# Expert layer: gates added to a cleared matrix in memory by indirect transfers, in place of one-hot products on TensorE

## The chip, the cores and the metric

The kernel runs on one core of a Trainium2 chip. Its time is the device time of one execution in microseconds (us); several executions give a median. The engines are named as in the profile: PE (TensorE, matrix products), DVE (VectorE), ACT (ScalarE), POOL (GpSimd, which here only issues transfers and a few fills), SP (SyncE, which issues transfers). Transfers between the chip's memory and the on-chip buffers run on 16 DMA engines.

## What is computed

A two-layer network over 512 tokens of width 1024: gated feed-forward layers, a dilated and a sparse attention, a hybrid mixer of a recurrence and convolutions, and at the end an expert layer with a final norm. The change is about the expert layer. It has 16,384 experts, each a row of `expert_u` and a row of `expert_v`; each token takes 8 heads x 16 experts:

```python
s = einsum("thpc,hpkc->thpk", q, sub_keys)      # two times 128 scores for each token and head
s1, i1 = top_k(s[:, :, 0], 16)
s2, i2 = top_k(s[:, :, 1], 16)
top_s, pos = top_k(all sums s1 + s2, 16)        # 16 of 256 pairs
idx = i1[...] * 128 + i2[...]                   # the expert's number
gate = softmax(top_s)
act = gelu(einsum("thkd,td->thk", expert_u[idx], x))
y = einsum("thk,thkd->td", gate * act, expert_v[idx])
```

## The kernel before

All weights stream through two slots of 128 x 2048 numbers (1 MB), called slabs. SP loads a slab into `raw`; ACT rounds it into `w_hi` (L104); DVE writes the rest, `w_lo` = `raw` - `w_hi` (L112, `split_lo`); PE makes each product of three (`x_hi`·`w_hi`, `x_lo`·`w_hi`, `x_hi`·`w_lo`: L124 to L126). A slot is free for the next load when DVE has split it, and PE can only use a slab that DVE has split. Each engine runs its own list of instructions strictly in order, so whatever stands ahead of a `split_lo` in DVE's list holds up PE.

The expert layer (`stage_peer`) treats the 512 tokens in two ways.

- The last 128 tokens (one per partition) go expert by expert: POOL gathers the row that each of the 128 tokens needs by one indirect transfer of 128 rows x 4 KB (`gather`, L2483), 128 such gathers of `peer_u` and 128 of `peer_v`; DVE takes a dot product of each gathered `peer_u` row with the token's input (`dot`, L2893) and later adds up the weighted `peer_v` rows (L2899).
- The first 384 tokens (three parts of 128, `TD` = 384) go densely: all 16,384 experts are multiplied with all 384 tokens, 64 slabs of `peer_u` ("key slabs", j = 0 to 63, `keys_of`), the activations go to memory (`act_dram`), and then 64 slabs of `peer_v` ("value slabs", `values`, L2566) with activation times gate (`products`, L2881) on the token side. For this the gates, 128 numbers a token, have to stand in a full matrix of 16,384 experts x 384 tokens (`gate_dram`, 25 MB).

The stage runs in three parts. In the **head part** DVE finds for head c = 0 to 7 the best experts (`best_of_each`, `best_of_pairs`, `names_and_gates`) while PE computes the first key slabs. At the end of `names_and_gates` of a head the expert numbers (`ph_names` for the last 128 tokens, L2855; `peer_sel` for all) and the gates (L2860) are there. In the **spread part**, key slabs j = 17 to 60, the gate matrix is made: for each token DVE builds one-hot matrices `ps_a` (first index, times gate) and `ps_b` (second index) (`one_hots`, L2870 and L2872; ACT makes every fourth `ps_a`, L2661 and L2667), PE multiplies them (`gate_tokens`, L2549: four tokens at a time, after each half of a key slab), ACT copies the result (L2674) and SP stores it (`store_gates`). Beside it POOL gathers `peer_u` rows and DVE takes three dot products a slab (`OPS_SPREAD`), with six row buffers (`WIDE`). Then come a few last key slabs and the **value part**, in which POOL loads activations (`load_act`) and gates (`load_gates`) and gathers the `peer_v` rows.

Of the kernel before, what the change touches and what calls it, by code (L numbers as in the profile page):

```python
# [17 lines left out]
F32 = mybir.dt.float32  # L18
# [7 lines left out]
P = 128  # L26
# [408 lines left out]
def stage_ffn(k, name, norm, gate, d=None, ada_base=None):  # L435
# [7 lines left out]
    with ExitStack() as ctx:  # L443
# [7 lines left out]
        silu_ready, prod_ready, hid_hi, hid_lo, y_ready = signals(  # L451
            k, ctx, "ffn_", ("silu", "prod", "hid_hi", "hid_lo", "y")).values()
# [14 lines left out]
        if ada:  # L467
            @blk.gpsimd
            def _(gp):
                ada.load_c(gp, d)  # L470
                with gp.Fori(0, 3) as i:
                    for m in range(2 * KT):
                        ada.load(gp, d, i, m)

# [1806 lines left out]
STEPS = 22  # L2281
# [3 lines left out]
SPREAD_AT = 17  # L2285
LAST_AT = SPREAD_AT + 40
TAIL_AT = LAST_AT + 4

# [3 lines left out]
ROWS = 4  # L2292
OPS_SPREAD = 3
WIDE = 6
N_WIDE = 40 * OPS_SPREAD
OPS_TAIL = (4, 4)
N_OPS = 2 * P

# [19 lines left out]
def stage_peer(k, d, norm, out):  # L2318
# [3 lines left out]
    NG = TD // 32  # L2322
# [3 lines left out]
    with ExitStack() as ctx:  # L2326
# [7 lines left out]
        rows, x_tok = sb("ph_rows", [P, ROWS, D]), sb("ph_x", [P, D])  # L2334
        names, dots, wts = sb("ph_names", [P, P], U32), sb("ph_dots", [P, P]), sb("ph_w", [P, P])
        acc = bank(k, 6, D)
        h_tok = sb("px_h", [P, NB, D])
        fin = sb("px_fin", [P, 3, P])[:, :, 0:NB]
# [15 lines left out]
        with ExitStack() as part:  # L2354
            sb = into(part)
            g = sb("ps_g", [P, 2, P, 32])
            st = sb("ps_t", [P, 3, TD])
            a, b = sb("ps_a", [P, 4, 4, P]), sb("ps_b", [P, 4, 4, P])
            minus_i, minus_g, dist = sb("ps_mi", [P, TD]), sb("ps_mg", [P, TD]), sb("ps_dist", [P, P])
        with ExitStack() as part:  # L2360
            sb = into(part)
            ai = sb("px_ai", [P, 2, 2, TD])
            gt = sb("px_g", [P, 2, NG, 4, 32])
            pd = sb("px_pd", [P, 2, TD])
            gh, gl = sb("px_gh", [P, 2, 2, TD], F32R), sb("px_gl", [P, 2, 2, TD], F32R)
            sq, ot, gain = sb("px_sq", [P, D]), sb("px_o", [P, 2, D]), sb("px_gain", [P, D])

        s = signals(k, ctx, "px_", (
            "const", "i16", "qc", "smm", "sc", "ch", "sub", "ex", "u", "ug", "chained", "tr", "st", "ab", "dist", "act_a", "mm",
            "g", "ht", "htc", "prod", "hi", "lo", "y", "sum", "sq", "mean", "std", "rinv", "o", "out0", "out1",  # L2370
            "act_out", "act_free", "g_out", "g_free", "names", "row_used", "ht3", "htc3", "x_tok", "acc", "gelu", "w", "gain"))
        row_in = list(signals(k, ctx, "px_", [f"row{j}" for j in range(ROWS)]).values())
        wide_in = list(signals(k, ctx, "px_", [f"wide{j}" for j in range(WIDE)]).values())

        def row_of(n):

            if n >= N_WIDE:
                return rows[:, (n - N_WIDE) % ROWS, :]
            return rows[:, n % WIDE, :] if n % WIDE < ROWS else h_tok[:, n % WIDE - ROWS, :]

        def row_signal(n):
            return row_in[(n - N_WIDE) % ROWS] if n >= N_WIDE else wide_in[n % WIDE]
# [3 lines left out]

        def spread_steps(eng, body, last):

            with eng.Fori(0, 5) as i:
                for n in range(8):  # L2390
                    body(i, n)
            for n in range(4):
                last(n)
# [24 lines left out]
        def store_gates(sp, m):  # L2418
            sp.wait_ge(s["g"], 8 * m + 8 + 4)
            sp.dma_start(k.g_dram[m], g[:, m % 2].rearrange("p i t -> p (i t)")).then_inc(s["g_out"], 16)  # L2420

        def free_gates(sp, m):
            sp.wait_ge(s["g_out"], 16 * m + 16)
            sp.sem_inc(s["g_free"], 1)

        @blk.sync
        def _(sp):
            sp.dma_start(keys[:], d["keys"]).then_inc(s["const"], 16)
            sp.dma_start(iota[:], d["iota"]).then_inc(s["const"], 16)
            sp.dma_start(x_tok[:], d["ffn_rows"]).then_inc(s["const"], 16)  # L2430
            sp.sem_inc(s["act_free"], 2)
            sp.sem_inc(s["g_free"], 2)
            keys_at = {slab_of_keys(j): j for j in range(N_U)}
            for m in range(2, AT_V + 64):
                load_slab(k, sp, 0, f + m)
                j = keys_at.get(m - 3)
                if j is not None:
                    if j > 0:
                        free_act(sp, j - 1)
                    if SPREAD_AT < j < TAIL_AT and (j - SPREAD_AT) % 4 == 0:  # L2440
                        free_gates(sp, (j - SPREAD_AT) // 4 - 1)
                    store_act(sp, j)
                    if j < LAST_AT and (j - SPREAD_AT) % 4 == 3 and j > SPREAD_AT:
                        store_gates(sp, (j - SPREAD_AT) // 4)
                    if LAST_AT <= j < TAIL_AT and (j - LAST_AT) % 2:
                        store_gates(sp, 10 + (j - LAST_AT) // 2)
                        free_gates(sp, 10 + (j - LAST_AT) // 2)
# [13 lines left out]
        def _(gp):  # L2461
# [8 lines left out]
            def load_gates(m):  # L2470
                if m >= 2:
                    gp.wait_ge(s["prod"], 4 * m - 4)
                gp.dma_start(gt[:, m % 2].rearrange("p g i t -> p g (i t)"),
                             k.g_dram[:, :, 128 * m:128 * m + 128].rearrange("g p n -> p g n")).then_inc(g_in[m % 2], 16)

            def gather(count):

                for n in range(asked[0], min(asked[0] + count, N_OPS)):
                    if n >= N_WIDE + ROWS:
                        gp.wait_ge(s["row_used"], n - ROWS + 1)  # L2480
                    elif n >= WIDE:
                        gp.wait_ge(s["row_used"], n - WIDE + 1)
                    gp.indirect_dma_start(row_of(n), None, d["peer_u" if n < P else "peer_v"],  # L2483
                                          bass.IndirectOffsetOnAxis(names[:, n % P:n % P + 1], 0)).then_inc(row_signal(n), 16)
# [11 lines left out]
            gather(OPS_TAIL[1])  # L2496
# [46 lines left out]
        def gate_tokens(pe, i, q):  # L2543

            pe.wait_ge(s["ab"], 16 * i + q + 1)
            pe.wait_ge(s["act_a"], 16 * i + q + 2)
            pe.wait_ge(s["g"], 16 * i + q + 1)
# [3 lines left out]
            last.then_inc(s["mm"], 1)  # L2551

# [22 lines left out]
        def _(pe):  # L2575
            pe.sem_inc(s["ug"], 4)
            pe.sem_inc(s["mm"], 4)
            norm_start(k, pe, f)
            query(pe, 0, 0, f)
            pe.wait_ge(s["const"], 48)  # L2580
# [15 lines left out]
            pe.wait_ge(s["chained"], 1)  # L2596
            pe.wait_ge(s["htc3"], 1)
            for j in range(3):
                for r in range(NBD):
                    last = nc.tensor.transpose(bank(k, 4 + j, P, r * P), sel[:, r, j, :], k.ident[:])  # L2600
                last.then_inc(s["tr"], 1)

            def step(i, n):
                keys_of(pe, 4 * i, SPREAD_AT + n, 4 * i, f + 8 + SPREAD_AT + n, lambda half: gate_tokens(pe, i, 2 * n + half))

            def last_step(n):
                def between(half):
                    for q in range(2):
                        gate_tokens(pe, 5, 4 * n + 2 * half + q)
                keys_of(pe, 0, LAST_AT + n, 0, f + 8 + LAST_AT + n, between)  # L2610
            spread_steps(pe, step, last_step)
            for half in range(2):
                keys_of(pe, 0, TAIL_AT + half, 0, f + 8 + TAIL_AT + half)
                for r in range(NBD):
                    if half == 0:
                        pe.wait_ge(s["g"], 4 * (TD // 16) + 4)
                    else:
                        pe.wait_ge(s["htc"], r + 1)
# [12 lines left out]
        def _(act):  # L2631
# [27 lines left out]
            def distance(i, q):  # L2659
                act.wait_ge(s["act_a"], 16 * i + q + 1)  # L2660
                A(dist[:], iota[:], ACT.Abs, bias=minus_i[:, bass.ds(64 * i + 4 * q + 3, 1)]).then_inc(s["dist"], 1)  # L2661

            def own_token(i, q):
                at = bass.ds(64 * i + 4 * q + 3, 1)
                act.wait_ge(s["mm"], 16 * i + q + 1)
                act.wait_ge(s["dist"], 16 * i + q + 1)
                A(a[:, q % 4, 3, :], dist[:], ACT.Relu, scale=minus_g[:, at], bias=st[:, 2, at]).then_inc(s["act_a"], 1)  # L2667

            def gates_out(i, q):
                act.wait_ge(s["mm"], 16 * i + q + 5)  # L2670
                if q % 8 == 0:
                    act.wait_ge(s["g_free"], 2 * i + q // 8 + 1)
                dst = g[:, q // 8, :, 4 * (q % 8):4 * (q % 8) + 4].rearrange("p i t -> p t i")
                A(dst, bank(k, 4 + q % 4).rearrange("p (t i) -> p t i", t=4), ACT.Copy).then_inc(s["g"], 1)  # L2674

# [9 lines left out]
            act.sem_inc(s["g"], 4)  # L2685
# [20 lines left out]
            for j in range(3):  # L2706
                act.wait_ge(s["tr"], j + 1)
                A(st[:, j, :], bank(k, 4 + j, TD), ACT.Copy).then_inc(s["st"], 1)
            A(minus_g[:], bank(k, 6, TD), ACT.Copy, scale=-1.0).then_inc(s["st"], 1)
# [519 lines left out]
```

## Time and profile before

| | us |
|---|---|
| median of 2 runs | 4015.4 (4013.42 to 4017.38) |
| span of the profiled execution | 4013.5 |
| head part, from the first head's gates to the last's (2769 to 2990) | 221 |
| spread part and last key slabs (2993 to 3474) | 481 |
| value part (3474 to 3972) | 498 |

Busy over the whole span: PE 3869.2 us (96%), DVE 2602.8 (65%), ACT 1598.1 (40%), POOL 556.3 (14%). The profile shows one execution; in it an engine's busy time, its waits and who ended them are given by line of the kernel. "PEclk" is the granted clock of TensorE as a share of its full 2.4 GHz. A span on POOL is the time in which it makes up the transfer, not that in which the transfer runs; "to landing" is the time from issue until the data has arrived.

### The profile page before, as it was taken

What the parts mean: (1) busy time and instruction counts of PE and PEld (TensorE: products, weight loads), DVE (VectorE), ACT (ScalarE), POOL (GpSimd) and SP (SyncE); (2) the same over time, 40 slices, a digit from 0 to 9 for tenths busy, and PEclk for the clock granted to TensorE, in tenths of its full rate; (3) what the DMA queues carried; (4) which work ended last, traced back from release to release, by engine and by line L of the source; (5) the groups of instructions that cost most, each with busy time, mean ns of one, the idle gap of its engine ahead of it and who ended that gap; (6) DMA issues with size and microseconds to landing.
All of it is one profiled execution on the core that took longest, in us unless ns stands there. A gap on an engine that the chain in (4) does not pass through costs nothing. (4 is left out here: it accounts for less than half of the span.)

```text
span 4013.5 us, 54684 instructions
## 1 busy us (share of the span) xinstructions
PE 3869.2 (96%) x19575; PEld 3241.7 (81%) x19575; DVE 2602.8 (65%) x4763; ACT 1598.1 (40%) x2237; POOL 556.3 (14%) x565
## 2 busy tenths in 40 slices
PE   7999999999999989998999999999999999999998
PEld 6888786887888878886668887668889999988886
DVE  6642776766663466427854324768998888687887
ACT  3222335335322232225863222543346666533333
POOL 1100000000110011000000000000015555233332
PEclk9999999999999989998999999989999999999999
DMA  7632321322662256323012222113349999899997
GB/s 285 228 130 94 135 98 45 112 89 79 221 224 95 109 178 226 131 89 93 1 64 95 94 100 89 64 42 117 118 170 342 350 351 348 308 353 353 352 357 271
DMA packets 140839, 702.11 MB, mean 175 GB/s; under 512 B 18791, under 2 KB 20166, under 8 KB 95182
## 3 DMA queue, kind: packets, MB, share of 16 engines
q1 hardware_dynamic: 66734, 424.29, 29.2%
q0 software_dynamic: 73952, 275.81, 19.1%
q8 instruction: 92, 1.51, 0.2%
q14 instruction: 61, 0.50, 0.0%
HBM read 637.06 MB, written 59.80 MB: 174 GB/s over the span
## 5 line engine op out<-in xcount | busy, mean ns | idle before, releaser
L112 DVE TENSOR_TENSOR w_lo<-raw,w_hi 128x2048 fp32r<-128x2048 f32 x331 | 758.5, 2292 | 700.1 <-ACT w_hi L104 697.9
L124 PE MATMUL ps<-x_hi,w_hi 128*128 128x512 f32 (+1 forms) x2768 | 1032.3, 373 | 20.4 <-DVE w_lo L112 16.0
L125 PE MATMUL ps<-x_lo,w_hi 128*128 128x512 f32 (+1 forms) x2768 | 1022.7, 369 | 0.0
L126 PE MATMUL ps<-x_hi,w_lo 128*128 128x512 f32 (+1 forms) x2768 | 1022.2, 369 | 0.0
L104 ACT ACTIVATE w_hi<-raw 128x2048 fp32r<-128x2048 f32 x331 | 632.5, 1911 | 650.0 <-PE ps L126 421.4
L124 PEld LDWEIGHTS ps<-x_hi,w_hi 128*128 128x128 f32 x2768 | 521.0, 188 | 94.6 <-issue 17.4
L125 PEld LDWEIGHTS ps<-x_lo,w_hi 128*128 128x128 f32 x2768 | 521.1, 188 | 68.3
L126 PEld LDWEIGHTS ps<-x_hi,w_lo 128*128 128x128 f32 x2768 | 520.7, 188 | 67.7
L2483 POOL DMA_INDIRECT ph_rows<-in_peer_u,ph_names x88 | 156.8, 1782 | 1201.5 <-DVE ph_names L2855 981.5
L2566 PE MATMUL ps<-w_hi,px_gh 128*128 128x512 f32 x768 | 299.0, 389 | 2.0 <-issue 1.6
L2566 PE MATMUL ps<-w_lo,px_gh 128*128 128x512 f32 x768 | 298.8, 389 | 0.0
L2566 PE MATMUL ps<-w_hi,px_gl 128*128 128x512 f32 x768 | 298.8, 389 | 0.0
L480 ACT ACTIVATE silu<-ps 128x512 f32<-128x512 f32 x88 | 52.6, 598 | 560.1 <-PE ps L126 559.0
L124 PE MATMUL ps<-hid_hi,w_hi 128*128 (+1 forms) x704 | 273.9, 389 | 0.0
L126 PE MATMUL ps<-hid_hi,w_lo 128*128 (+1 forms) x704 | 273.9, 389 | 0.0
L125 PE MATMUL ps<-hid_lo,w_hi 128*128 (+1 forms) x704 | 273.9, 389 | 0.0
L133 PE MATMUL ps<-w_hi,x_hi 128*128 128x512 f32 (+1 forms) x672 | 257.2, 383 | 7.1 <-DVE w_lo L112 4.8
L134 PE MATMUL ps<-w_lo,x_hi 128*128 128x512 f32 (+1 forms) x672 | 255.7, 380 | 0.0
L135 PE MATMUL ps<-w_hi,x_lo 128*128 128x512 f32 (+1 forms) x672 | 255.6, 380 | 0.0
L510 DVE TENSOR_TENSOR silu<-silu,ps 128x512 f32<-128x512 f32 x88 | 60.4, 687 | 285.9 <-ACT silu L480 285.9
L184 DVE SCALAR_TENSOR_TENSOR ada_ring<-ada_ring,ps 128x1024 f32<-128x1024 f32 x160 | 187.7, 1215 | 19.6 <-DMA ada_ring<-in_w_ada 13.5
L2566 PEld LDWEIGHTS ps<-w_hi,px_gh 128*128 128x128 f32 x768 | 144.2, 188 | 32.6 <-issue 1.9
(432 smaller groups left out, 5661.6 us busy)
## 6 DMA issues: line engine op xcount, KB each, us to landing
raw<-in_slabs SPq DMA_DIRECT2D x331, 1024.0 KB, 4.9
ada_ring<-in_w_ada POOLq DMA_DIRECT2D x160, 512.0 KB, 5.6
act_dram<-px_act SPq DMA_DIRECT2D x64, 384.0 KB, 6.6
gate_dram<-ps_g SPq DMA_DIRECT2D x12, 2048.0 KB, 11.6
px_g<-gate_dram POOLq DMA_DIRECT2D x32, 768.0 KB, 8.1
px_ai<-act_dram POOLq DMA_DIRECT2D x64, 384.0 KB, 6.5
h_dram<-h SPq DMA_DIRECT2D x2, 2048.0 KB
h<-h_dram SPq DMA_DIRECT2D x2, 2048.0 KB, 8.2
```

Of the source, the lines that this page charges most:

```text
L104: k.nc.scalar.activation(k.whi[:, c % 2, :], k.raw[:, c % 2, :], ACT.Copy).then_inc(k.hi_in, 1)
L112: nc.vector.tensor_tensor(k.wlo[:, c % 2, :], k.raw[:, c % 2, :], k.whi[:, c % 2, :].bitcast(F32), ALU.subtract).then_inc(k.raw_free, 1)
L124: mm(out, hi, rhs_hi, start=start, stop=False)
L125: mm(out, hi, rhs_lo, start=False, stop=False)
L126: return mm(out, lo, rhs_hi, start=False, stop=stop)
L133: mm(out, x_hi, hi, start=start, stop=False)
L134: mm(out, x_hi, lo, start=False, stop=False)
L135: return mm(out, x_lo, hi, start=False, stop=stop)
L184: ve.scalar_tensor_tensor(slot, slot, 1.0, self.c, ALU.mult, ALU.mult, accum_out=k.mod[:, bass.ds(16 * i + m + 8 * self.base, 1)]).then_in ...
L510: nc.vector.tensor_tensor(sil[:, c % 2, :], sil[:, c % 2, :], bank(k, 2 + c % 2), ALU.mult).then_inc(prod_ready, 1)
L2483: gp.indirect_dma_start(row_of(n), None, d["peer_u" if n < P else "peer_v"], bass.IndirectOffsetOnAxis(names[:, n % P:n % P + 1], 0)).then ...
L2566: last = nc.tensor.matmul(bank(k, 2 * r + dh), x, w[:, slot, at:at + T], start=first and half == 0 and n == 0, stop=final and half == 1 an ...
```

## The change

The one-hot products are gone: `one_hots`, `gate_tokens`, ACT's part and the stores. In their place:

- A gate matrix `gate_dram` of one number per row (expert x 384 + token) is cleared in the feed-forward layer ahead of the mixer (`ffn11`): POOL fills a tile with zeros and stores it 32 times, each store after the one before has landed.
- In `names_and_gates` DVE computes for each head the row numbers (`ph_spots`, 3 parts x 16 columns) with two more instructions.
- POOL adds the gates by indirect transfers with an addition at the destination (`spread`): one for each head, part and choice, 8 x 3 x 16 = 384, each of 128 single numbers (one per token). A head's additions wait for that head's gates, and for each part until the head before's additions of that part have landed (two heads may have chosen the same expert). All 384 (`SPOTS_FIRST`) stand ahead of the first gather; none are left for between the gathers (`SPOTS_STEP` = 0).
- The dot products are spread over key slabs j = 17 to 62, two or three a slab (`dot_ops`), with eight row buffers (`ROWS`) in place of six and four. `load_gates` reads the new layout; the first one comes after all `peer_u` gathers and the first eight `peer_v` gathers, and after all additions have landed.

The first lines of the diff stand in `stage_ffn` and run for `ffn11` only.

```diff
+            def _(gp):
+                nc.gpsimd.memset(zero[:], 0.0).then_inc(zero_set, 1)
...
+                for m in range(N_CLEAR):
+                    if m >= 1:
+                        gp.wait_ge(k.zeroed, 16 * m)
+                    gp.dma_start(whole[:, m * CLEAR:(m + 1) * CLEAR], zero[:]).then_inc(k.zeroed, 16)
...
+SPOTS_FIRST = HEADS * NBD * 16
+SPOTS_STEP = 0
+def dot_ops(j):
+    return 0 if j < DOTS_AT else 2 + (36 * (j - DOTS_AT + 1) // 46 - 36 * (j - DOTS_AT) // 46) if j < 63 else 0
...
+                for c, r, n in spot_list[spotted[0]:spotted[0] + count]:
+                    if n == 16 * c:
+                        if r == 0:
+                            gp.wait_ge(s["ch"], STEPS * (c + 3))
+                        if c > 0:
+                            gp.wait_ge(spread_in[r], 16 * 16 * c)
+                    gp.indirect_dma_start(k.g_dram, bass.IndirectOffsetOnAxis(spots[:, r, n:n + 1], 0),
+                                          sel[:, r, 2, n:n + 1], None, compute_op=ALU.add).then_inc(spread_in[r], 16)
+                    spotted[0] += 1
+            spread(SPOTS_FIRST)
             gp.wait_ge(s["names"], HEADS)
-            gather(WIDE)
-            for n in range(40):
-                gather(OPS_SPREAD)
-            gather(OPS_TAIL[0] - (WIDE - ROWS))
-            gp.wait_ge(s["g_free"], 12 + 2)
+            gather(ROWS)
+            for j in range(DOTS_AT, 63):
+                gather(dot_ops(j))
+                spread(SPOTS_STEP)
+            assert spotted[0] == len(spot_list)
+            for r in range(NBD):
+                gp.wait_ge(spread_in[r], 16 * P)
             for c in range(2):
                 load_gates(c)
                 load_act(c)
...
-            def gate_tokens(pe, i, q):
-                pe.wait_ge(s["ab"], 16 * i + q + 1)
...
-                for t in range(4):
-                    last = nc.tensor.matmul(bank(k, 4 + q % 4, P, t * P), b[:, q % 4, t, :], a[:, q % 4, t, :],
-                                            start=True, stop=True)
-            for j in range(3):
-                for r in range(NBD):
-                    last = nc.tensor.transpose(bank(k, 4 + j, P, r * P), sel[:, r, j, :], k.ident[:])
...
+                link(i, c, V.scalar_tensor_tensor(whole, sel[:, 0:NBD, 0, at], float(P), sel[:, 0:NBD, 1, at],
+                                                  ALU.mult, ALU.add))
+                V.scalar_tensor_tensor(spots[:, :, at], whole, float(TD), spot0.unsqueeze(2).to_broadcast([P, NBD, 16]),
+                                       ALU.mult, ALU.add)
...
-                for q in range(2):
-                    one_hots(i, 2 * n + 4 + q, 16 * i + 2 * n + q + 5)
-                for m in range(OPS_SPREAD):
-                    dot(8 * OPS_SPREAD // WIDE, i, OPS_SPREAD * n + m)
...
+            for j in range(DOTS_AT, N_U):
+                split_lo(k, 0, f + 8 + j + 1)
+                if j == 63:
+                    V.wait_ge(g_in[0], 16)
+                    products(0, 0)
+                    lows(0, 0)
+                for m in range(dot_ops(j)):
+                    dot(0, 0, at)
+                    at += 1
```

On POOL, the start of the expert layer's list, before. A row with xN is N alike instructions; the branch ahead is the entry of the stage:

```order
L2460 UNCONDITIONAL_BRANCH
L2483 DMA ph_rows<-in_peer_u,ph_names 128x1024 x4
L2483 DMA px_h<-in_peer_u,ph_names 128x1024 x2
L2483 DMA ph_rows<-in_peer_u,ph_names 128x1024 x4
L2483 DMA px_h<-in_peer_u,ph_names 128x1024 x2
```

The same place, and the feed-forward layer's clear ahead of it, in the changed kernel:

```order
L479 MEMSET gate_zero 128x1536
L485 DMA gate_dram<-gate_zero 128x1536 x32
L443 UNCONDITIONAL_BRANCH
L71 ISA x64
L2447 UNCONDITIONAL_BRANCH
L2483 DMA gate_dram<-peer_sel,ph_spots 6291456x1 x384
L2468 DMA ph_rows<-in_peer_u,ph_names 128x1024 x128
L2468 DMA ph_rows<-in_peer_v,ph_names 128x1024 x8
L2460 DMA px_g<-gate_dram 128x4x384
```

The 384 additions (L2483 of the changed kernel) now stand between the start of the stage and the first gather, and the first load of gates stands behind 136 gathers.

On DVE, behind the last head's `names_and_gates`, before (the split of key slab 17, then the token input `ph_x`, then one-hots):

```order
L112 TENSOR_TENSOR w_lo<-raw,w_hi 128x2048
L2936 SCALAR_TENSOR_TENSOR ph_x<-px_h,norm_r,ph_x 128x1024
L2870 TENSOR_SCALAR ps_a<-pr_iota,ps_t 128x128 x3
L2872 TENSOR_TENSOR ps_b<-ps_t,pr_iota 128x512
L2870 TENSOR_SCALAR ps_a<-pr_iota,ps_t 128x128 x3
```

The same place in the changed kernel (L2804 is `dot`):

```order
L112 TENSOR_TENSOR w_lo<-raw,w_hi 128x2048
L2846 SCALAR_TENSOR_TENSOR ph_x<-px_h,norm_r,ph_x 128x1024
L112 TENSOR_TENSOR w_lo<-raw,w_hi 128x2048
L2804 SCALAR_TENSOR_TENSOR ph_rows,ph_dots<-ph_rows,ph_x 128x1024 x2
L112 TENSOR_TENSOR w_lo<-raw,w_hi 128x2048
L2804 SCALAR_TENSOR_TENSOR ph_rows,ph_dots<-ph_rows,ph_x 128x1024 x3
```

The one-hots are gone, and the first two dot products stand between the splits of key slabs 18 and 19.

## Rows read from the trace of the kernel before

**Rows 1.** Chain of work that ended last: start us, us, what
```profile
3002.46 0.89 PE ps L2549 x8
3007.51 0.89 PE ps L2549 x8
...
3401.67 1.78 PE ps L2549 x16
...
3472.69 1.61 issue
3474.30 498.04 PE ps L2566 x2196
3972.43 1.93 ACT w_hi L104
```

**Rows 2.** Busy time of each engine in three stretches, with counts, clock, DMA
```profile
core 0: us, PE busy (x) PEld busy (x) DVE busy (x) ACT busy (x) POOL busy (x), PEclk, DMA share, GB/s
2769.00:2990.00 221.00, 208.56 (x1131) 192.78 (x1131) 215.74 (x903) 85.14 (x85) 0.00 (x0) 1.00 0.37 127
2993.00:3400.00 407.00, 407.00 (x2576) 407.00 (x2577) 343.18 (x612) 247.47 (x366) 226.11 (x122) 1.00 0.94 347
```

**Rows 3.** Timeline of PE at the start of the spread part
```profile
2992.98 0.44 PE L124 MATMUL ps<-x_hi,w_hi 128*128 128x384 f32 x1 [1.26 <-DVE w_lo L112]
2993.26 0.33 PE L125 MATMUL ps<-x_lo,w_hi 128*128 128x384 f32 x1
...
2997.07 0.33 PE L126 MATMUL ps<-x_hi,w_lo 128*128 128x384 f32 x1
```

**Rows 4.** Expert numbers and gates of the heads: duration min/median/max, first and last start
```profile
L2855 DVE SCALAR_TENSOR_TENSOR ph_names<-peer_sel x8: 174/175/177, 2768.2 to 2989.6; 128x16 uint32<-128x16 f32 x8
L2860 DVE TENSOR_TENSOR peer_sel<-pr_ex,pr_den x8: 224/225/225, 2768.8 to 2990.2; 128x64 f32<-128x64 f32 x8
```

**Rows 5.** Timeline of POOL: the first gathers, and two during dot products
```profile
2991.40 2.30 POOL L2483 DMA_INDIRECT ph_rows<-in_peer_u,ph_names  x1 [0.30 <-issue]
2994.00 0.94 POOL L2483 DMA_INDIRECT ph_rows<-in_peer_u,ph_names  x1 [0.30 <-issue]
...
3008.40 3.06 POOL L2483 DMA_INDIRECT ph_rows<-in_peer_u,ph_names  x1 [0.30 <-issue]
```

**Rows 6.** Timeline of DVE beside the last of these
```profile
3007.21 1.22 DVE L2893 SCALAR_TENSOR_TENSOR ph_rows<-ph_rows,ph_x 128x1024 f32<-128x1024 f32 x1
3008.36 2.28 DVE L112 TENSOR_TENSOR w_lo<-raw,w_hi 128x2048 fp32r<-128x2048 f32 x1
```

**Rows 7.** The gathers' line: duration ns min/median/max, and issue to landing
```profile
L2483 POOL DMA_INDIRECT ph_rows<-in_peer_v,ph_names x128: 932/990/2744, 3461.7 to 3984.0; - x128
DMA to landing us min/median/max: 4.4/7.8/17.5
```

**Rows 8.** Groups on POOL by form: count | busy us, mean ns
```profile
L2483 POOL DMA_INDIRECT ph_rows<-in_peer_u,ph_names x88 | 156.8, 1782 | 1201.5 <-DVE ph_names L2855 981.5 <-DVE ph_rows L2893 201.5 <-issue 18.5
L174 POOL DMA_DIRECT2D ada_ring<-in_w_ada x160 | 84.5, 530 | 483.7 <-DVE ada_ring L184 433.8 <-ACT ps L167 39.6 <-issue 9.8
```

**Rows 9.** Groups on DVE between 2769 and 2990: count | busy us, mean ns
```profile
L112 DVE TENSOR_TENSOR w_lo<-raw,w_hi 128x2048 fp32r<-128x2048 f32 x21 | 48.1, 2290 | 0.5
L2849 DVE TENSOR_TENSOR pr_eq<-pr_pf,pr_iota 128x1024 bf16<-128x1024 bf16 x14 | 17.1, 1225 | 0.5
L2851 DVE TENSOR_TENSOR pr_pr<-pr_eq,pr_ixf 128x1024 bf16<-128x1024 bf16 x14 | 9.7, 692 | 0.5
```

**Rows 10.** The page: queue of POOL's transfers; gate loads with median us to landing
```profile
q0 software_dynamic: 73952, 275.81, 19.1%
px_g<-gate_dram POOLq DMA_DIRECT2D x32, 768.0 KB, 8.1
```

**Rows 11.** Transfers of 64 single numbers (the line of `nq_gcol`): issue to landing
```profile
DMA to landing us min/median/max: 6.0/6.8/7.7
```

**Rows 12.** Busy time in a stretch of the feed-forward layer `ffn11` (columns as in rows 2)
```profile
2200.00:2300.00 100.00, 100.00 (x443) 82.81 (x442) 34.57 (x28) 28.62 (x28) 0.00 (x0) 1.00 0.28 96
```

More of the change, by code:

```diff
@@ L2280 @@
 HEADS, TOPK = 8, 16
-STEPS = 22
+STEPS = 23
 N_U = 64
@@ L2353, in stage_peer @@
             iota16 = sb("pr_iota16", [P, 16], BF16)
[L2354 to L2359, printed above, removed]
+            whole = pr[:].rearrange("p r n m -> p (r n m)")[:, 0:2 * NBD * 16].bitcast(F32).rearrange("p (r n) -> p r n", r=NBD)
         with ExitStack() as part:
@@ L2385, in stage_peer @@
         blk = ctx.enter_context(nc.Block(no_gpsimd_drain=True))
[L2387 to L2393, printed above, removed]
         def value_steps(eng, body, between=None):
@@ L2485, in gather, with spread @@
                     asked[0] = n + 1
-            gp.wait_ge(s["names"], HEADS)
-            gather(WIDE)
-            for n in range(40):
-                gather(OPS_SPREAD)
-            gather(OPS_TAIL[0] - (WIDE - ROWS))
-            gp.wait_ge(s["g_free"], 12 + 2)
+            spot_list = [(c, r, 16 * c + n) for c in range(HEADS) for r in range(NBD) for n in range(16)]
+            spotted = [0]
+            def spread(count):
+                for c, r, n in spot_list[spotted[0]:spotted[0] + count]:
[7 more added lines that the diff above has]
+                    spotted[0] += 1
@@ L2595, in _ @@
                     last.then_inc(s["ht3"], 1)
[L2596 to L2611 removed]
+            two_step(pe, TAIL_AT - DOTS_AT, lambda i, c: keys_of(pe, i, c, i, f + 8 + c), DOTS_AT)
             for half in range(2):
@@ L2614, in _ @@
                 for r in range(NBD):
[L2615 to L2618, printed above, removed]
+                    pe.wait_ge(s["htc"] if half else s["htc3"], r + 1 if half else 1)
                     for q in range(4):
@@ L2745, in _ @@
                     act.wait_ge(s["ht"], NBD * half + r + 1)
-                    if half == 0 and r == 0:
-                        act.wait_ge(s["row_used"], N_WIDE)
                     A(h_tok[:, r, T * half:T * half + T], bank(k, 4 + r), ACT.Copy).then_inc(s["htc"], 1)
@@ L2862, in names_and_gates @@
                 assert made[0] == STEPS
-            def one_hots(i, q, at_i):
-                if at_i is not None:
-                    ve.wait_ge(s["mm"], at_i)
-                for t in range(3):
-                    at = bass.ds(64 * i + 4 * q + t, 1)
-                    V.tensor_scalar(a[:, q % 4, t, :], iota[:], st[:, 0, at], st[:, 2, at], ALU.is_equal, ALU.mult)
-                which = st[:, 1, bass.ds(64 * i + 4 * q, 4)].unsqueeze(2).to_broadcast([P, 4, P])
-                V.tensor_tensor(b[:, q % 4, :, :], which, iota[:].unsqueeze(1).to_broadcast([P, 4, P]),
-                                ALU.is_equal).then_inc(s["ab"], 1)
             def products(h, j):
@@ L2962, in _ @@
                     lows(0, 0)
-                for m in range(OPS_TAIL[n] if n < 2 else 0):
+                for m in range(dot_ops(j)):
                     dot(0, 0, at)
```

163 lines of the change are left out of this document (42 added, 121 removed).

## The prediction

> **What bounds the kernel now.** I read the chain of waits first, from its end, since the change sits in the last 1250 us. In the value part it is one run of products, 498 us without a gap; in the spread part it shows PE alone, a group of gate products every 5.05 us, 80 such rows up to 3401 and 8 longer ones behind [rows 1]. The reader is to see that PE never waits there: the table by stretches has PE busy for 407.0 of 407 us, DVE for 343, and POOL for 226; the DMA engines are 94% busy at 347 GB/s, but delay nothing [rows 2]. In the head part it is DVE that has no gaps, busy 215.7 of 221 us, and POOL does nothing at all [rows 2]. So the spread part is worth what is taken off PE, the head part what is put on DVE, and POOL has had slack. The question is what happens when POOL gets 384 more transfers ahead of gathers for which DVE, and behind DVE PE, wait.
>
> **What is removed.** A product of a key slab starts every 0.1732 us (22 steps from 2993.26 to 2997.07), 24 of them are 4.16 us [rows 3]; the half slab takes 5.05 us, so the gate products cost 0.89 us a time and 1.78 us in the last four slabs [rows 1]. 80 x 0.89 + 8 x 1.78 = **85.4 us** off PE. DVE's and ACT's one-hot work and the gate stores lay beside this, and PE waited for none of it. A slab is then 48 x 0.1732 = 8.31 us. In that time the DMA engines have to carry 1049 KB of slab, 393 KB of activations and 2.78 gathers (128 over 46 slabs) of 524 KB: 2.90 MB, 349 GB/s, which the 347 GB/s of rows 2 show to be possible; I add nothing for it, though it has no margin.
>
> **What is added off the path.** The clear writes 25 MB during `ffn11`, where the DMA engines are 28% busy at 96 GB/s and PE has no gap [rows 12]. At the rate of rows 2 it is 72 us of transfer in a layer of 33 slabs, some 360 us at its 96 GB/s: nothing, hidden under the products. Were the slabs late by it, a large part of 72 us could show. On DVE two instructions come to each head, 0.17 to 0.22 us by the nearest rows [rows 4], about 0.4 us with the link: 8 x 0.4 = **3.2 us**, on the path, as DVE is full. The last head's gates then come at 2990.4 + 3.2 = 2993.6 and PE begins key slab 17 at 2993.0 + 3.2 = 2996.2 [rows 3, 4].
>
> **What is added on POOL.** The trace has no adding transfer, so I bound it. Nearest is a gather: indirect, 128 rows, 0.990 us median, 0.94 in a short case [rows 5, 7], and 0.30 us to the next [rows 5]. Below is a plain transfer of 128 rows, 0.530 [rows 8]; above, a gather among DVE's dots and splits, 1.782 on average [rows 8]. I take 0.99 + 0.30 = **1.29 us** an addition (0.83 to 2.08), as its list of 128 row numbers is read as a gather's is.
>
> While the heads run it is more. A gather issued at 3008.40 took 3.06 us, to 3011.46, and the split from 3008.36 ended at 3010.64; the one at 2991.40 took 2.30, beside the split for which PE waited until 2992.98 [rows 3, 5, 6]. So a gather that meets a DVE instruction with two inputs in SBUF waits for its end. In the head part these are mainly 21 splits of 2.29, 14 of 1.225 and 14 of 0.692 us [rows 9], in all about a third of the time. The mean wait is half the sum of their squares over 221 us: (110 + 21 + 7 + 2 for small ones) / 2 / 221 = 0.32 us; 1.61 us an addition.
> The Trainium skill, page "SBUF — State Buffer", section "Who interferes with whom", says that DVE with two SBUF inputs contends with GpSimd's reads, but also that tensor_tensor was not seen to stall a transfer's issue. Rows 5 and 6 show the stall, for a transfer that reads row numbers. Without the stall the additions would end at 2769 + 384 x 1.29 = 3264, and the sum would be 4200 in place of 4246.
>
> The first gates are there at 2769.4 [rows 4]. Until 2993.6 POOL issues 224.2 / 1.61 = 139 additions; a head brings 48 every 31.6 us, which is 76 us of issue, so POOL is never out of work. 245 are left, and with DVE idle (below) they take 245 x 1.29 = 316 us. **The last is issued at about 3310.** The waits for the head before's landings cost nothing: 32 other additions (41 us) lie between, and a gather lands 7.8 us after issue, at most 17.5 [rows 7].
>
> **What waits for it.** All 384 stand ahead of the first gather in POOL's list, and the first dot product stands ahead of the split of key slab 19 in DVE's. PE runs slabs 17 and 18, to 2996.2 + 2 x 8.31 = 3012.8, and stops. DVE waits from about 3000, and with it every later split, load and activation. PE goes on when two gathers have been issued and landed and two dots and a split are done: 0.3 + 4.4 (the least landing, as the queues are empty) + 1.29 + 1.22 + 2.29 = 9.5 us [rows 6, 7], at 3319.5. **PE stands still for 307 us.** It can't be made up: from there on PE is again without gaps, and DVE needs 2.29 + 2.78 x 1.22 = 5.7 us a slab, POOL 2.78 x 1.78 + 0.3 each = 5.8 at most.
>
> Two small terms. The first load of gates now stands behind all `peer_u` gathers and eight more, and can't go before the last dot, late in slab 62. With two issues at 1.29 and 8.1 of landing [rows 10] the gates are there about when PE has finished slab 63 (8.31 us later), and a product and its split are still to come: an allowance of 5 us, in place of 1.61 us of issue [rows 1], **+3 us**. After 307 us without work PE's first products may come at the lower of the clock's two levels: an allowance of **3 us**; the trace shows 1.00 throughout these stretches.
>
> **Sum**, against the span of 4013.5: + 3.2 + 306.7 - 85.4 + 3 + 3 = + 230.5, 4244. The median lies 1.9 above the span: **4246 us**, 5.7% slower. In general the time is the end of the additions + 936 us.
>
> **Rivals.**
> - *The additions end in time* (other side). If POOL were through when the dots are due, about 3013, the time would be 3013 + 936 = 3949, or 1.7% faster; at about 3000, with nothing waiting, 3936. The point that decides is an end at 3079, which is 0.81 us an addition, wait and gap included. For it speaks that the payload is 512 bytes; against it, that no POOL transfer of 128 rows in the trace comes under 0.53 + 0.30, and that 139 of 384 are issued while the heads' instructions are in the way. Chance 0.03, half of it at most past 2%.
> - *Cheap additions*, 0.83 to 1.1 us each with the gap. At 0.83: 224.2 / 1.15 = 195 in the head part, 189 x 0.83 = 157 us, end at 3150, time 4086. Chance 0.10.
> - *Dear additions*. Each number needs a read of source and destination, three accesses where a gather's row has two; half as much again is 1.485 + 0.30 = 1.79 us: 224.2 / 2.11 = 106, 278 x 1.79 = 496, end at 3490, time 4426. At the bound of 2.08: 224.2 / 2.40 = 93, 291 x 2.08 = 605, end at 3599, time 4535. For it speaks the extra access; against it that issue is the reading of 128 row numbers, as in a gather. Chance 0.17. The Trainium skill, page "Collectives: The Full Stack", section "The bandwidth ceiling: the fold count and why AG ≠ RS ≠ AR", says that a transfer that adds has two read descriptors for each piece; no run here shows it yet, and by it the dear case would hold.
> - *The landing bounds, not the issue.* The engines handle 73952 packets in 19.1% of 16 x 4013.5 us: 0.166 us a packet [rows 10], 8 packets of a transfer on each engine, 1.33 us. If a single number with its read, addition and write takes twice as long, POOL is held back to 2.65 us: 2769 + 384 x 2.65 = 3787, time 4723. If each addition waited for the landing of the one before, 6.8 us as for transfers of 64 single numbers [rows 11], it would be 5380 and 6316. For it speaks that a write depends on a read from memory; against it, that gathers are issued 1.29 us apart and land 7.8 us later, so that several are under way [rows 5, 7], and that the program asks for landings only a head later. Chance 0.10.
>
> **Chances and range.** Forecast (1.1 to 1.6 us an addition, 4180 to 4350): 0.60. With the cases above: 0.03, 0.10, 0.17, 0.10. 4246 is the likeliest. The range takes the forecast, the upper half of the cheap case and most of the dear one: 4130 to 4500, some 0.8. Faster by over 2%, under 3935: 0.02. Within 2%, which is about what a measurement here can tell from no change, is up to 4096: the rest of the first rival and the floor of the cheap case, 0.05. Slower: 0.93.
>
> **What would show it.** Right: the 384 additions on POOL without gaps from 2769 on, about 1.6 us apart until 2994 and 1.3 after; the first gather at about 3310; a hole in PE, ACT and DVE from 3013 to there, with DVE's dot as what ends last; after it slabs of 8.31 us without gate products; `ffn11` unchanged; heads 0.4 us longer. Wrong: POOL idle between heads, so that additions are cheap; the additions spaced by landings of the head before; slabs longer than 8.31 us after the hole, so that the DMA engines are the bound; or a longer `ffn11`.

## The result, and the profile after

| | us | ratio to before |
|---|---|---|
| before, median of 2 runs | 4015.4 (4013.42 to 4017.38) | |
| after, median of 2 runs | 4454.19 (4453.55 to 4454.83) | 1.1093 (95% interval 1.1072 to 1.1114) |
| forecast | 4246, range 4130 to 4500 | 1.057 |

The changed kernel is 10.9% slower: the sign, the place and the mechanism as forecast, at nearly twice the size. The span of the profiled execution is 4451.8 us.

The page shows the shape first: total busy time of the engines, then three rows of the span in 40 slices (111 us each), then the shares of the chain that ended last.

```profile
PE 3788.1 (85%) x18798; PEld 3160.5 (71%) x18798; DVE 2475.8 (56%) x4395; ACT 1437.1 (32%) x1944; POOL 1115.3 (25%) x982
...
PE   7999999999998999999999999990000399999998
...
POOL 1100000001000100010100001888888743333332
PEclk9999999999999999999999989995555699999999
...
POOL gate_dram L2483 14%; PE ps L2558 11%; PE ps L124 3%; PE ps L125 3%; PE ps L126 3%; DVE ps L2810 0%; DVE w_lo L112 0%; DMA ph_rows<-in_peer_u,ph_names 0%; DVE ph_rows L2910 0%; PE ps L413 0%; PE ps L417 0%; PE ps L414 0%; PE ps L2593 0%; DVE pr_eq L2770 0%; DVE peer_sel L2774 0%
```

PE has four empty slices, where POOL is at 8, and one at 3, where POOL is at 7. PE's busy time is 81 us less than before: the gate products are gone. A line of POOL, the additions (L2483 of the changed kernel), now makes up 14% of the chain.

The waits between 2700 and 3700 (engine and line, what it waited for: us in total, times, longest us) tell who waits for whom:

```profile
PE ps L124 <- DVE w_lo L112: 531.6, 15, 511.5
...
DVE ph_rows L2804 <- DMA ph_rows<-in_peer_u,ph_names: 524.1, 5, 519.2
POOL gate_dram L2483 <- issue: 116.8, 383, 0.3
```

One wait of PE for a split, 511.5 us; behind it one wait of DVE's dot product (L2804) for a gathered row, 519.2 us; POOL itself waits only for its own 0.30 us between two transfers, 383 times. The chain (start us, us, what) shows the link at the hole's end:

```profile
3514.26 1.55 POOL gate_dram L2483
3515.81 0.30 issue
3516.11 1.00 POOL ph_rows L2468
3517.11 0.30 issue
3517.41 5.18 DMA ph_rows<-in_peer_u,ph_names
...
3522.62 1.23 DVE ph_rows L2804 x2
3523.86 2.21 DVE w_lo L112
...
3526.20 0.68 PE ps L124
```

The last addition, the first two gathers, their landing, the dots, the split, PE: the order of the prediction, 10.4 us from end of additions to PE (9.5 forecast). The term that grew is in the additions' own line (count: duration ns min/median/max, first and last start; then issue to landing):

```profile
L2483 POOL DMA_INDIRECT gate_dram<-peer_sel,ph_spots x384: 1547/1547/3572, 2769.7 to 3514.3; - x192
...
DMA to landing us min/median/max: 2.9/3.0/7.8
```

1.547 us where a gather takes 0.990 [rows 7], and 0.99 was the price taken. Busy times by stretch (columns as in rows 2: PE, PEld, DVE, ACT, POOL, clock, DMA share, GB/s):

```profile
2769.00:2994.00 225.00, 208.20 (x1121) 192.51 (x1121) 219.57 (x913) 85.16 (x85) 192.94 (x104) 0.99 0.53 125
2994.00:3516.00 522.00, 19.07 (x109) 18.44 (x107) 6.98 (x10) 7.89 (x8) 436.41 (x281) 0.52 0.24 6
...
3600.00:3700.00 100.00, 100.00 (x579) 100.00 (x578) 66.60 (x81) 33.60 (x36) 40.80 (x34) 1.00 0.96 348
2200.00:2300.00 100.00, 100.00 (x443) 82.82 (x442) 33.47 (x28) 28.62 (x28) 9.05 (x17) 1.00 0.63 234
```

In the head part POOL makes up 104 additions, 192.94 / 104 = 1.855 us each; 280 are left, at 1.55 + 0.30 = 1.85, and end at 3515.8. After the hole PE has no gap and 579 products in 100 us (0.173 each), so slabs of 8.31 us, with the DMA engines at 96% and 348 GB/s. `ffn11` carries the clear (234 GB/s in place of 96 [rows 12]) and PE has no gap there either.

### The profile page after: what moved, and what is told of

The parts are those of the page before. It is cut to its first block and busy times, and to the rows that moved or that the text cites. A ratio compares the mean times of both kernels' runs of the same rounds, so it can differ in the third digit from the quotient of the medians.

```text
span 4451.8 us, 51816 instructions
## 1 busy us (share of the span) xinstructions
PE 3788.1 (85%) x18798; PEld 3160.5 (71%) x18798; DVE 2475.8 (56%) x4395; ACT 1437.1 (32%) x1944; POOL 1115.3 (25%) x982
## 5 line engine op out<-in xcount | busy, mean ns | idle before, releaser
L2483 POOL DMA_INDIRECT gate_dram<-peer_sel,ph_spots x384 | 629.4, 1639 | 602.6 <-DVE peer_sel L2785 485.8
L2804 DVE SCALAR_TENSOR_TENSOR ph_rows<-ph_rows,ph_x 128x1024 f32<-128x1024 f32 x128 | 150.5, 1221 | 524.1 <-DMA ph_rows<-in_peer_u,ph_names 524.1
L2626 ACT ACTIVATE px_act<-ps 128x384 f32<-128x384 f32 x128 | 62.8, 492 | 834.2 <-PE ps L126 834.1
```

The lines of the kernel that those rows point to most:

```text
L2483: gp.indirect_dma_start(k.g_dram, bass.IndirectOffsetOnAxis(spots[:, r, n:n + 1], 0), sel[:, r, 2, n:n + 1], None, compute_op=ALU.add).the ...
L2626: A(ge[:, j % 2, half, :], bank(k, 2 * (j % 2) + half, TD), ACT.Gelu_apprx_tanh).then_inc(s["ug"], 1)
L2804: V.scalar_tensor_tensor(row, row, 1.0, x_tok[:], ALU.mult, ALU.mult, accum_out=dots[:, bass.ds(turns * ROWS * i + n, 1)]).then_inc(s["row ...
```

## Experiments

What is settled by the traces: POOL's list runs without a gap from 2769 to 3516, and from 3015 on (3526.2 less the wait of 511.5) PE waits for it. What is open: whether the rest of the change is worth what the sum said (85 us), what in an addition costs 0.56 us more than a gather, whether that price is for numbers or for transfers, and whether another order would hide it. The rival to "the adding is dear" is that a store of 128 scattered single numbers is dear in that form, added or not; the rival to "POOL's work is too much" is that only its place, ahead of the first gather, is bad. The first and the last experiment have several runs (4 and 5, which spread by 5 and 7 us); the other four are one run each, with differences of 46 to 213 us.

### No additions at all

```diff
-            spread(SPOTS_FIRST)
             gp.wait_ge(s["names"], HEADS)
...
-                spread(SPOTS_STEP)
-            assert spotted[0] == len(spot_list)
-            for r in range(NBD):
-                gp.wait_ge(spread_in[r], 16 * P)
```

> The changed kernel (4454 us) without any of the 384 additions: the gate matrix is cleared and read, but stays zero, so the first 384 tokens get no expert output. All else stays: the clear, the two DVE instructions a head, the 136 gathers ahead of the gate load, no gate products on PE. Theory 1 (the whole loss is the hole behind the additions; without it the other terms of the prediction hold): 4015.4 + 4.6 (heads, as the profile of the changed kernel has them) - 85.4 (gate products) + 4 (first gate load) = about 3939 us, PE without a hole between 3000 and 3400, key slabs of 8.31 us. Theory 2 (a part of the loss is elsewhere: the clear, or the DMA engines at 349 GB/s that stretch the key slabs): over 3980 us, with waits of DVE for rows or of ACT for slabs in the part after 3000.

Measured: 3940.18 us (3937.04 to 3941.93), ratio 0.9814 (0.9798 to 0.9831). A stretch of the spread part, and the start of the value part in the chain:

```profile
3000.00:3200.00 200.00, 200.00 (x1156) 200.00 (x1155) 130.86 (x157) 67.24 (x72) 82.02 (x69) 1.00 0.98 365
```

```profile
3388.24 5.99 issue
```

The hole is gone and PE has no gap: 1156 products in 200 us, 8.31 us a slab, with the DMA engines at 98%. The expected sum took 4.6 us for the heads from the changed kernel; in this run they are 2.6 longer than before (224.0 us between the first and the last head's names, 2766.7 to 2990.7; 221.4 before [rows 4]). So by measured terms: 4015.8 (before, beside these runs) - 85.4 + 2.6 (heads) + 4.4 (5.99 in place of 1.61 [rows 1] for the first loads) = 3937.4. What is removed was priced right within 3 us, and all of the loss comes with the additions. As long as the rest of the kernel stays as it is, no order that hides the additions can gain more than this 1.9%.

### Writes in place of additions

```diff
-                                          sel[:, r, 2, n:n + 1], None, compute_op=ALU.add).then_inc(spread_in[r], 16)
+                                          sel[:, r, 2, n:n + 1], None).then_inc(spread_in[r], 16)
```

> The 384 transfers write their numbers in place of adding them (where two heads chose the same expert, one gate is lost). Number, size, direction, row numbers and waits stay. In the changed kernel an addition takes 1.547 us of POOL and 0.30 to the next, where a gather takes 0.94 to 0.99. Theory 1 (the addition itself makes the issue dearer, by the extra access for each number): 0.94 to 0.99 us each, the last issued at about 3270 to 3310, 4205 to 4246 us. Theory 2 (it is the direction, from the buffers to memory, or the single numbers, not the addition): 1.55 us each and 4450 us.

Measured: 4240.79 us. The transfers' line, and their group (count, busy us, mean ns, idle before):

```profile
L2483 POOL DMA_INDIRECT gate_dram<-peer_sel,ph_spots x384: 964/971/2984, 2770.0 to 3300.5; - x192
```

```profile
L2483 POOL DMA_INDIRECT gate_dram<-peer_sel,ph_spots x384 | 414.9, 1080 | 600.6 <-DVE peer_sel L2785 484.0 <-issue 116.3 <-DVE pr_top L2748 0.3
```

The same 384 transfers to the same rows, without the addition: 0.971 us. So neither the direction nor the single number costs anything over a gather's 0.990; the adding form costs 1.547 - 0.971 = **0.576 us** of POOL's time in each. By the means, which hold the waits for DVE too, it is 1.639 (192.94 + 436.41 us for 384 in the changed kernel) - 1.080 = 0.559, for 384 of them 215 us, and the time falls by 4454.2 - 4240.8 = 213. The prediction priced a scattered write.

The two forms differ in more than the adding. POOL's queue in the changed kernel from 3100 to 3400, and here from 3050 to 3250 (packets, MB, share of 16 engines):

```profile
q0 software_dynamic: 23291, 0.09, 22.2%
```

```profile
q0 software_dynamic: 5024, 0.09, 1.9%
```

The first holds 163 transfers, 143 packets each; the second 158, 32 packets each, for the same 128 numbers. So an addition goes out about number by number and a write does not, and this run can't tell the price of the adding from that of the finer cutting.

### Half the numbers in each addition

```diff
-                    gp.indirect_dma_start(k.g_dram, bass.IndirectOffsetOnAxis(spots[:, r, n:n + 1], 0),
-                                          sel[:, r, 2, n:n + 1], None, compute_op=ALU.add).then_inc(spread_in[r], 16)
+                    gp.indirect_dma_start(k.g_dram, bass.IndirectOffsetOnAxis(spots[0:64, r, n:n + 1], 0),
+                                          sel[0:64, r, 2, n:n + 1], None, compute_op=ALU.add).then_inc(spread_in[r], 16)
```

> Each of the 384 additions carries the numbers of partitions 0 to 63 only (half of the first 384 tokens get no gates). Theory 1 (the price of an addition is per number: 1.55 us is some 0.3 plus 128 times 10 ns): about 0.9 us each, the last issued at about 3260, 4200 us. Theory 2 (the price is per transfer): 1.5 us each, 4440 us.

Measured: 4408.42 us. The additions' line:

```profile
L2483 POOL DMA_INDIRECT gate_dram<-peer_sel,ph_spots x384: 1385/1398/3517, 2771.6 to 3469.1; - x192
```

1.398 us for 64 numbers against 1.547 for 128: 0.149 for 64 of them, 2.3 ns each, and, on a straight line through these two points (an estimate), 1.25 us that don't hang on the number. So the 0.576 us can't be a second reading of 128 rows alone: all that hangs on the number is 0.30. The packets halve nearly as the numbers do (3100 to 3400, 177 additions, 80 packets each):

```profile
q0 software_dynamic: 14160, 0.06, 17.8%
```

64 packets fewer are worth 0.149 us; at this rate the 111 packets that an addition has over a write would be some 0.26 of the 0.576 us (an estimate). What takes the rest isn't told by a run here; for a plan it means that fewer transfers help, and smaller ones hardly do.

### Additions between the gathers

The first 108 ahead of the gathers, then six behind each slab's gathers. All waits and buffers stay.

```diff
-SPOTS_FIRST = HEADS * NBD * 16
-SPOTS_STEP = 0
+SPOTS_FIRST = 108
+SPOTS_STEP = 6
```

> 108 additions ahead of the first gather, then 6 behind the gathers of each of 46 key slabs; nothing else is changed. Theory 1 (POOL's issue time is the bound, in whatever order: 6 x 1.85 + 2.78 x 1.29 us and some 2 us of meeting DVE's instructions are 17 us for a key slab that PE does in 8.31): no single hole, but PE half idle all through the key slabs, their end at about 3800, 4330 us (4290 to 4380), with the last part of POOL's list free of gaps. Theory 2 (the loss is the order alone: additions between gathers are hidden): 3950 to 4000 us.

Measured: 4336.76 us. A stretch of the spread part, POOL's group, and two waits between 2900 and 3900:

```profile
3200.00:3400.00 200.00, 125.07 (x613) 121.92 (x612) 66.87 (x81) 36.32 (x39) 167.69 (x107) 0.81 0.67 179
```

```profile
L2483 POOL DMA_INDIRECT gate_dram<-peer_sel,ph_spots x384 | 720.7, 1877 | 600.9 <-DVE peer_sel L2785 484.1 <-issue 116.8
```

```profile
DVE ph_rows L2804 <- DMA ph_rows<-in_peer_u,ph_names: 486.1, 79, 11.8
PE ps L124 <- DVE w_lo L112: 286.0, 40, 18.2
```

The one wait of 519.2 us has become 79 short ones, and POOL still has no gap but its 0.30 us: 107 x 0.30 + 167.69 = 199.8 of 200 us. The order gives back 117 us, as PE works beside POOL, but PE is at 63% in this stretch. POOL has 276 additions and 128 gathers to issue beside 46 slabs of 8.31 us (382 us), and the additions are dearer here, 1.877 on average over all 384, since DVE works: 276 x 2.18 + 128 x 1.30 = 768 us. So POOL is the bound in this order as in the first; that it stands ahead of the gathers was 117 us of the loss, the amount is the rest.

### Dots late, additions where they are

The dots are taken out of slabs 17 to 49 and put, ten or so a slab, into 50 to 62. So DVE's splits don't stand behind a gather while POOL adds.

```diff
-    return 0 if j < DOTS_AT else 2 + (36 * (j - DOTS_AT + 1) // 46 - 36 * (j - DOTS_AT) // 46) if j < 63 else 0
+    return 0 if j < 50 else 128 * (j - 49) // 13 - 128 * (j - 50) // 13 if j < 63 else 0
```

> The changed kernel with its 128 dot products (and the gathers that follow them) moved from key slabs 17 to 62 to key slabs 50 to 62, about ten a slab; all 384 additions stay ahead of the first gather. Theory 1 (the hole is there because a dot product that waits for POOL stands ahead of the split of slab 19; the additions themselves disturb nothing): PE works on without a hole up to slab 51, about 3280, then waits for the first gather at about 3516 as in the changed kernel, then 13 slabs with ten gathers of 524 KB each, 75 MB at 350 GB/s = 215 to 245 us: value part from about 3750 to 3775, 4290 to 4315 us, still 7% slower than before. Theory 2 (additions slow other work also where nothing stands behind them in line): key slabs 19 to 50 longer than 8.31 us, 4400 us or more.

Measured: 4343.59 us, 29 us above the expected range. Two stretches, and two waits between 2900 and 3900:

```profile
3000.00:3250.00 250.00, 250.00 (x1445) 250.00 (x1444) 69.42 (x31) 82.40 (x91) 213.41 (x121) 1.00 0.65 178
3250.00:3545.00 295.00, 41.06 (x237) 40.74 (x236) 9.17 (x4) 15.79 (x16) 247.13 (x158) 0.57 0.28 21
```

```profile
PE ps L124 <- DVE w_lo L112: 368.8, 18, 278.4
...
DVE ph_rows L2804 <- DMA ph_rows<-in_peer_u,ph_names: 327.9, 31, 272.9
```

The mechanism held: with the same additions ahead of the gathers PE runs without a gap from 3000 to 3250. That shows the middle link: PE stood still because a dot product stood ahead of a split in DVE's list, not because of the additions' traffic. The gain is smaller than expected for a reason that POOL's group of additions shows; beside it, the start of the value part in the chain:

```profile
L2483 POOL DMA_INDIRECT gate_dram<-peer_sel,ph_spots x384 | 659.2, 1717 | 603.0 <-DVE peer_sel L2785 486.2 <-issue 116.8
```

```profile
3802.12 499.53 PE ps L2558 x2196
```

The splits that go on beside the additions slow them (1.717 on average; 1.639 in the changed kernel), so the last is issued at 3545.7 in place of 3514.3. These 31 us are the miss. From the last addition's end (3547) to the value part it takes 255 us, within what was expected (3516 to 3750 or 3775).

### Only what POOL has room for

The traces give a size. Before the first gather POOL has room for the 104 additions of the head part; in the spread part of the kernel before it is busy for 226 of 407 us [rows 2], with slack for some tens more. So one part of 128 tokens (128 additions) fits, and three (384) don't. This kernel is built on the kernel before: tokens 0 to 127 get their gates by 128 additions into a matrix of their own (8 MB, cleared in `ffn11`), 100 ahead of the first gather and one with each three gathers; the other 256 tokens (`TG`) by one-hot products as before, 64 groups of four tokens in place of 96.

```diff
-    NG = TD // 32
+    NG = TG // 32
...
+            spread(SPOTS_FIRST)
             gp.wait_ge(s["names"], HEADS)
             gather(WIDE)
             for n in range(40):
                 gather(OPS_SPREAD)
+                spread(1)
...
+                    V.tensor_tensor(pd[:, half, 0:P], ai[:, j % 2, half, 0:P], gt2[:, (j // 2) % 2, 2 * (j % 2) + half, :],
+                                    ALU.mult)
```

> A mixed version, built on the kernel before: the gates of one of the three dense parts (tokens 0 to 127) are added in memory by 128 transfers into a matrix of their own, 100 of them ahead of the first gather and one behind each three gathers after that; the gates of the other two parts are made by one-hot products as before (64 groups of four tokens in place of 96). Theory 1 (POOL has room for about a hundred additions of 1.85 us in the 225 us of the heads, 104 were seen there, and for the rest between the gathers): no hole in PE; 32 groups x 0.89 us less of gate products, 4.6 us more for the heads: 4015.4 - 28.4 + 4.6 = about 3991 us, 0.6% faster than before (3983 to 4000). Theory 2 (POOL's list is still too long where the gathers begin, or the additional gate load and product of a value slab cost time in a part without slack): 4015 us or more, with DVE waiting for rows after 2994 or PE waiting in the value part.

Measured: 3995.89 us (3990.82 to 3997.94), ratio 0.9949 (0.9935 to 0.9962): 0.5% faster than before, a small gain, but the slowest of its five runs lies under the fastest of nine of the kernel before beside them (4013.85). The spread part, the additions, PE's wait in 2990 to 3400, and the heads' numbers:

```profile
2998.00:3400.00 402.00, 397.47 (x2465) 397.29 (x2466) 322.73 (x539) 221.70 (x318) 266.13 (x156) 1.00 0.96 351
```

```profile
L2521 POOL DMA_INDIRECT gate_dram<-peer_sel,ph_spots x128: 1552/1572/3578, 2770.9 to 3297.3; - x128
```

```profile
PE ps L124 <- DVE w_lo L112: 4.9, 2, 4.0
```

```profile
L2900 DVE SCALAR_TENSOR_TENSOR ph_names<-peer_sel x8: 174/176/178, 2769.6 to 2994.9; 128x16 uint32<-128x16 f32 x8
```

PE is busy for 397.5 of 402 us. 32 groups fewer of 0.89 us [rows 1] are -28.4; 18.6 are left of them (4014.5, before, beside these runs, less 3995.9): 3.9 go to the heads (225.3 us between the first and the last names; 221.4 before [rows 4]) and 4.9 to PE's wait, as the first gather is issued at 3009 in place of 2991 [rows 5], which makes 19.6, and the rest is less than the spread of the runs. With only 16 additions to a head POOL also waits for landings of the head before, 14.0 us in five waits, one of them, 2.77 us, ahead of the last head's additions. So the idea of the change pays, a little, when its amount is set by what POOL can issue.

## Why the prediction was right, and which term was too small

**Removed work.** -85.4 us: right. The run without additions ends within 3 us of the sum with it.

**The clear and the heads.** The clear cost nothing: the first head's numbers come at 2768.2 in both kernels [rows 4], and `ffn11` has no gap. The heads are 4.6 us longer where 3.2 was forecast; the last names tell it (2994.2; 2989.6 before [rows 4]):

```profile
L2776 DVE SCALAR_TENSOR_TENSOR ph_names<-peer_sel x8: 174/176/177, 2768.2 to 2994.2; 128x16 uint32<-128x16 f32 x8
```

Without additions it is 2.6 us, so the two instructions cost less than forecast, and 2.0 come with the additions, a term that the prediction didn't have. One group of DVE's shows where (2769 to 2989; without additions, then in the changed kernel):

```profile
L2759 DVE CAST pr_pf<-pr_pu 128x256 bf16<-128x256 uint32 x7 | 2.1, 294 | 0.2
```

```profile
L2763 DVE CAST pr_pf<-pr_pu 128x256 bf16<-128x256 uint32 x7 | 4.0, 577 | 0.2
```

7 x (0.577 - 0.294) = 2.0 us: beside POOL's additions this cast takes twice as long.

**The price of an addition**, the step that failed: 0.99 + 0.30 = 1.29 us was taken "as its list of 128 row numbers is read as a gather's is". It is 1.547 + 0.30 = 1.85. The bounds (0.83 to 2.08) held it; the choice within them was wrong. The run with plain writes shows how: reading the list and writing single numbers costs what a gather does, and the adding form 0.576 more. The rival "dear additions" had 1.485 + 0.30 = 1.79 us and 4426 us; it was 28 us short, and it is this case (chance 0.17), not the likeliest one (1.1 to 1.6 us, 0.60), that came about. That 4454 lies within the range is owed to this rival's share in it, not to the price that was chosen. Its reason, an extra access for each number, isn't shown: what hangs on the number is 0.30 us in all. The Trainium skill, page "Collectives: The Full Stack", section "The bandwidth ceiling: the fold count and why AG ≠ RS ≠ AR", says of the adding step of a collective that it has two read descriptors for each piece, and that this is its cost rather than the adding, as the ring of read descriptors is the limit. Here the issue grows by 1.547 / 0.971 = 1.59, which goes the same way, but in POOL's time: the DMA engines are idle for some three quarters of the hole. For the last rival's point, the landing, the row of POOL's queue in the changed kernel (under "Writes in place of additions") gives 0.222 x 16 x 300 us / 23291 = 46 ns a packet, and an addition lands after 3.0 us: the landing bounds nothing, and no wait of POOL for a landing of the head before is in the changed kernel's list.

**The wait for DVE**: right, in size (in the head part an addition takes 1.855 on average, 0.31 over its 1.547; the sum had 0.32) and in kind. The first addition shows it alone, on POOL and on DVE (start us, us):

```profile
2769.66 3.57 POOL L2483 DMA_INDIRECT gate_dram<-peer_sel,ph_spots  x1 [485.77 <-DVE peer_sel L2785]
```

```profile
2769.40 2.29 DVE L112 TENSOR_TENSOR w_lo<-raw,w_hi 128x2048 fp32r<-128x2048 f32 x1
```

The split ends at 2771.69; 1.55 us later, at 3.57 from its start, the addition ends (2773.23). Two more additions show that it takes two inputs: one begins beside `pr_eq`, which has two, the other beside a reduction, which has one. In the head part seven additions begin beside each of these, and all go the same way:

```profile
2987.76 2.60 POOL L2483 DMA_INDIRECT gate_dram<-peer_sel,ph_spots  x1 [0.31 <-issue]
2990.66 1.55 POOL L2483 DMA_INDIRECT gate_dram<-peer_sel,ph_spots  x1 [0.30 <-issue]
```

```profile
2987.71 1.23 DVE L2770 TENSOR_TENSOR pr_eq<-pr_pf,pr_iota 128x1024 bf16<-128x1024 bf16 x1
...
2989.70 1.22 DVE L2774 TENSOR_REDUCE peer_sel<-pr_pr 128x64 f32<-128x1024 bf16 x1
```

The Trainium skill, page "SBUF — State Buffer", section "Who interferes with whom", says that DVE with two SBUF inputs contends with GpSimd's reads, but also that tensor_tensor was not seen to stall a transfer's issue. The rows agree with the first and not with the second, in a transfer that reads row numbers; the measurement decides.

**The hole.** 307 us forecast, 511.5 measured. By the measured price the forecast's own working gives 104 additions in the head part (139 forecast) and 280 x 1.85 = 518 behind it: the miss of 204 us is in that one term.

**The small terms.** The first load of gates: 5.72 us in the chain (at 3905.49) where 5 was allowed, and 1.61 before. The clock: 3 us were allowed; PE's timeline at the end of the hole shows 0.32 us from product to product until 3530.5, and 0.17 then, at a granted clock of 0.50 (the lower level, 1.2 GHz) in 3526 to 3530 (columns as in rows 2):

```profile
3526.20 0.68 PE L124 MATMUL ps<-x_hi,w_hi 128*128 128x384 f32 x1 [511.49 <-DVE w_lo L112]
...
3530.20 0.49 PE L124 MATMUL ps<-x_hi,w_hi 128*128 128x384 f32 x1
3530.52 0.35 PE L125 MATMUL ps<-x_lo,w_hi 128*128 128x384 f32 x1
3530.71 0.34 PE L126 MATMUL ps<-x_hi,w_lo 128*128 128x384 f32 x1
3530.88 0.34 PE L124 MATMUL ps<-x_hi,w_hi 128*128 128x384 f32 x1
```

```profile
3526.00:3530.00 4.00, 3.80 (x12) 3.81 (x13) 4.00 (x8) 0.00 (x0) 3.39 (x3) 0.50 0.83 243
```

That is 4 us at half speed, some 2 us lost.

**The sum again**, with measured terms: 4013.5 - 85.4 + 4.6 + 511.5 + 4.1 (first loads) + 2 (clock) + 1.4 (from the value part's first product to the end of the span, 540.6 us from 3911.2 on; 539.2 before) = 4451.7; the span is 4451.8. The general form, end of additions + 936, holds for three prices: 3515.8, 3470.5 and 3301.5 (the additions, half of the numbers, the writes) give 4451.8, 4406.5 and 4237.5, and 4454.2, 4408.4 and 4240.8 were measured, 2 to 3 us more.

What stays open: why an addition's issue is 0.576 us longer than a write's, and what its fixed part is. The runs show that it lies in the time of POOL's own instruction, hangs little on the count of numbers and comes with more packets, not what POOL does in it.

## What to carry to other kernels

In these runs an indirect transfer costs the issuing engine per transfer, nearly whatever it carries: count the transfers, multiply by the issue time of *that* form (an adding one is not a gather), and see whether the engine has this time where they stand in its list; a share of 14% busy over the span says nothing about it. Where work is moved to an engine with slack, move as much as the slack holds: a third of this change gains 0.5%, the whole of it loses 10.9%. And where an engine's list is in order, look for what the first waiting instruction holds up: here two gathers held up a dot, the dot a split, and the split the busiest engine for 511 us.

## What the runs showed of the hardware

- An indirect transfer that adds takes 1.547 us of POOL's time for 128 numbers and 1.398 for 64; one that writes 0.971; a gather of 128 rows of 4 KB 0.94 to 0.99. Some 0.30 us lie between two in each case.
- An addition of 128 numbers leaves 143 packets in POOL's queue, one of 64 numbers 80, a write of 128 numbers 32.
- Such a transfer that begins beside a DVE instruction with two inputs in SBUF is made up only when that is at its end (2.60 us in place of 1.55 beside `pr_eq`); one beside a reduction with one input is not held up (1.55). On average it is 1.855 in the head part and 1.877 over the run with additions between the gathers.
- The other way, a DVE cast of 128x256 took 0.577 us beside additions and 0.294 without them.
- An addition lands 3.0 us after its issue (median), sooner than a gather of 4-KB rows, 7.2 in the changed kernel and 7.8 before.
- PE's granted clock was at the lower level (0.50) in the hole and for 4 us of work behind it, then 1.00.
